# A two-layer decoder trunk in f32: the experts computed densely from streamed tables instead of gathered row by row

## The chip, the core and the metric

The kernel runs on one core of one Trainium2 chip. The core has TensorE (PE, matmuls), VectorE (DVE), ScalarE (ACT), GpSimd (POOL) and a queue engine (SP) that issues DMAs. The metric is the device time of one execution in microseconds. Everything is float32.

## The reference

The input is 256 tokens of width 1024. Each of the two layers is a token mixer and then an expert mixer, each with an RMS norm ahead and a residual addition behind. The mixer of layer 0 is stick-breaking attention (8 heads) beside gated linear attention (4 heads); that of layer 1 is a chunked spatial gating unit. A last RMS norm ends it. The part that the change is about is the expert mixer:

```
q = (h @ w_q).reshape(T, 8 heads, 2, 128)
scores = einsum('thpd,hpnd->thpn', q, subkeys)          # 128 keys per half
top_s, top_i = top_k(scores, 16)
cand = top_s[..., 0, :, None] + top_s[..., 1, None, :]  # 16 x 16 pairs
best_s, pos = top_k(cand, 16);  gate = softmax(best_s)
idx = top_i0 * 128 + top_i1 (at pos)                    # one of 16384 experts
act = gelu(einsum('td,tkd->tk', x, u_tab[idx]))         # 8 x 16 = 128 per token
out = einsum('tk,tkd->td', gate * act, v_tab[idx])
```

So each token picks 128 of 16384 experts. An expert is a row of 1024 in table u and a row of 1024 in table v. Both tables of a layer are 64 MiB each.

## The kernel before, in words

Tokens lie on the 128 partitions, in two blocks of 128 (b = 0, 1). The residual is x, the normed input h, its transpose hT. A list, PLAN, names all stages in one order by hand; every engine walks it (walk) and does its own part of each stage, so the list sets the order of the work on each engine. PSUM has eight banks: four accumulators (acc, two halves of 512 columns for each block) and four work banks that are claimed in turn (claim_bank) and released by the engine that copies them out. Weights come in chunks of 1024 by 512, in two halves of 1 MB, into one of nine places in on-chip memory that weight_rooms picks beforehand.

The experts of a layer and block are 128 gather steps. In step k GpSimd issues an indirect DMA (line 686) that fetches for each token the u and v rows of its k-th expert, 128 x 8 KB, into one of eight slots of ring. VectorE multiplies the u half with h and sums (line 1229); ScalarE takes gelu of the sum, multiplies it by the gate and writes it on the diagonal of a 128 x 128 matrix (lines 875 to 878); PE multiplies that diagonal with the v half, two matmuls of 512 columns, and adds to acc, which was started with x (lines 1572 and 1580). Then the slot is free again.

gather_with lays the stages of other work between the gather steps: while the experts of (layer 0, block 0) are gathered, the rest of the layer-0 mixer for block 1, the queries (query_tile, line 1367), key scores (line 1562) and rankings (TOPK) of the other heads are done; the layer-1 mixer of block 0 (trunk_for: ZPROJ through tall, line 1350; MIXG, MIXT, MIXO through sgu_out, line 1382) runs between the gather steps of (0, 1), that of block 1 between those of (1, 0). Only the first part, up to the ranking of the first head at about 146 us, runs with no gathers beside it: norm, transposes (line 1295), PROJQK (wide, line 1339), PROJV, attention, GLA, OUT of block 0 (line 1543).

Ranking one head of one block on VectorE takes the best 16 of 128 keys for each half (max, index, replace, max, index), the 16 x 16 sums, the best 16 of these, and two picks by one-hot products (lines 1078 to 1135).

The end, FINISH, takes the norm of the last block straight from acc and stores it.

Of the kernel before, what the change touches and what calls it, by code (L numbers as in the profile page):

```python
# [22 lines left out]
SLOTS = 8  # L23
STEPS = NE
PARTS = 4
PHEADS = PH // PARTS
PQ = 2 * PHEADS
WB = 4

BATCHES = 6
# [7 lines left out]
LAST_COL = 11  # L41
VNORM_COL = 14


def banks_of(kind, args):
    return {"TRANSPOSE": lambda: 2 * len(args[0]), "PROJQK": lambda: 4, "PROJV": lambda: NBLK,
            "RANK": lambda: 1, "ALPHA": lambda: 1, "GQ": lambda: 1, "GK": lambda: 1, "GG": lambda: 1, "GV": lambda: 1,
            "KD": lambda: 2, "GS": lambda: NBLK, "KV": lambda: 2 if args[0] == 0 else 1, "SOUT": lambda: 1,
            "GLAREAD": lambda: 1, "GLAT": lambda: 1,
            "VEC": lambda: 2, "VVEC": lambda: 2,  # L50
            "QPROD": lambda: 1, "QDOT": lambda: 1,
            "ZPROJ": lambda: 1, "MIXG": lambda: 1, "MIXT": lambda: 1, "MIXO": lambda: 1,
            }.get(kind, lambda: 0)()

TAKES = {"HTAKE": "TRANSPOSE", "STAKE": "SOUT", "GLATAKE": "GLAT", "QTAKE": "QPROD", "DTAKE": "QDOT", "QMORE": "QPROD", "ZMORE": "ZPROJ", "OMORE": "MIXO",
         "ZTAKE": "ZPROJ", "GTAKE": "MIXG", "TTAKE": "MIXT", "OTAKE": "MIXO"}
PIECES_OF = {"QMORE": 4, "ZMORE": 2, "OMORE": 2}


def first_chunk_holds(layer, m):

    return layer == 0 and m == 0


def chunks_of(kind, args):

    if kind == "QPROD":
        layer, b, m, heads = args  # L70
        return int(layer == 1 or (b == 0 and not first_chunk_holds(layer, m)))
    if kind in ("GG", "GV"):
        return int(kind == "GG" and args[0] == 0)
    return {"PROJQK": 2, "PROJV": 1, "GQ": 1, "WOUT": 2, "ZPROJ": 1, "MIXO": 2}.get(kind, 0)
# [21 lines left out]
N_ROOMS = 9
TK_PARTS = 6


def gather_with(layer, b, *schedules):  # L100

    behind = {}
    for step, stage in (entry for schedule in schedules for entry in schedule):
        behind.setdefault(step, []).append(stage)
    out, at = [("ACC", layer, b)], 0
    for step in range(STEPS):
        if step in behind or step + 1 == STEPS:
            out.append(("GATHER", layer, b, at, step + 1))
            out += behind.get(step, [])
            at = step + 1  # L110
    return out


def transposed(norm, *blocks):
    return [("TRANSPOSE", blocks, norm), ("HTAKE", blocks, norm)]


def scored(layer, b, m, heads):

    q = (layer, b, m, heads)  # L120
    return [("QPROD", *q)] + [("QMORE", *q, i) for i in range(1, 2 * len(heads))] + [("QTAKE", *q), ("QDOT", *q)]


def projected(at, layer, b, m, gap=2):

    q = (layer, b, m, ALL)
    steps = [int(at + gap * i) for i in range(TILES)]
    done = steps[-1] + 1
    return ([(steps[0], ("QPROD", *q))] + [(steps[i], ("QMORE", *q, i)) for i in range(1, TILES)]
            + [(done, ("QTAKE", *q)), (done + 1, ("QDOT", *q)), (done + 3, ("DTAKE", *q))])  # L130


def ranked_now(layer, b, hd):

    out = [("TOPK", layer, b, hd, part) for part in range(TK_PARTS)]
    return out[:4] + [("GEXP", layer, b, hd)] + out[4:]


def ranked(at, layer, b, hd, gap=1):

    out = [(at + gap * part, ("TOPK", layer, b, hd, part)) for part in range(TK_PARTS)]
    return out[:4] + [(at + gap * 4, ("GEXP", layer, b, hd))] + out[4:]


def normed(at, name, b):

    vec = [(at + 1, ("VEC", name, b))] if name in GAINS else []
    return [(at, ("NORM", name, (b,)))] + vec + [(at + 1, ("NMEAN", name, b)), (at + 2, ("NSCALE", name, b))]


def normed_now(name, *blocks):

    return [("NORM", name, blocks)] + [(part, name, b) for b in blocks for part in ("NMEAN", "NSCALE")]


def mixed(at, b, k):

    return [(at, ("MIXG", b, k)), (at + 2, ("GTAKE", b, k)), (at + 3, ("MIXT", b, k)), (at + 5, ("TTAKE", b, k))]


def trunk_for(b, gap, order, between={}):

    out = [(0, ("QKEYS", 1))] if b == 0 else []
    out += [(1, ("ADD", 0, b))] + normed(2, "mix1", b) + [(5, ("TRANSPOSE", (b,), "mix1")), (6, ("HTAKE", (b,), "mix1"))]
    at = 7
    for j in order:
        steps = [int(at + gap * q) for q in range(Z_PIECES)]
        out += [(steps[0], ("ZPROJ", b, j))] + [(steps[q], ("ZMORE", b, j, q)) for q in range(1, Z_PIECES)]
        end = steps[-1]
        at += gap * Z_PIECES  # L170
        out += [(end + 1, ("ZTAKE", b, j))]
        if j == 7:
            out += [(end + 2, ("VNORM", b)), (int(at), ("VVEC", b, 0)), (end + 4, ("VMEAN", b)), (end + 5, ("VSCALE", b, 0))]
        elif j < 4:
            if j == 0:
                out += [(int(at), ("VVEC", b, 1)), (int(at) + 1, ("VSCALE", b, 1))]
            if order[0] == 4:
                out += mixed(end, b, j)
            elif j == 0:
                for i, k in enumerate((2, 3, 0)):  # L180
                    out += mixed(int(at) + 2 + 2 * i, b, k)
            elif j == 1:
                out += mixed(end + 1, b, j)
        if j in between:
            out += projected(at, 1, *between[j], gap)
            at += gap * TILES
    for n in range(2):
        steps = [int(at + gap * q) for q in range(O_PIECES)]
        out += [(steps[0], ("MIXO", b, n))] + [(steps[q], ("OMORE", b, n, q)) for q in range(1, O_PIECES)]
        at += gap * O_PIECES  # L190
        out += [(steps[-1] + 2, ("OTAKE", b, n))]
    at = steps[-1] + 2
    out += normed(at + 1, "ffn1", b) + [(at + 4, ("TRANSPOSE", (b,), "ffn1")), (at + 5, ("HTAKE", (b,), "ffn1"))]
    return sorted(out + projected(at + 5, 1, b, 0, 1.5) + ranked(at + 14, 1, b, 0), key=lambda entry: entry[0])

# [1458 lines left out]
```

## Time and profile before

| | |
|---|---|
| runs of the kernel | 1610.34, 1610.89, 1612.07 us; median 1610.89 |
| the profiled execution | span 1611.4 us from first to last instruction; the profile holds no other time of it |
| PE | 1434.2 us busy, 89% |
| DVE, ACT, POOL | 61%, 41%, 41% |
| DMA | 626.57 MB moved, mean 389 GB/s |
| chain that ended last | PE 42%, DMA 33%, DVE 10%, ACT 6% |

A row of the profile names the line, the engine, the operation, what is written and read, how many there are, the busy time and the mean of one. Neighbouring matmuls overlap in time, so the mean of one is longer than the distance from one to the next. A busy share is the share of time in which an engine had at least one instruction running.

### The profile page before, as it was taken

How to read it: one execution, taken by the hardware profiler on the slowest of the kernel's cores; microseconds unless marked ns; L12 is line 12 of the kernel's file. 1: busy time of each engine (PE TensorE's matmuls, PEld its weight loads, DVE VectorE, ACT ScalarE, POOL GpSimd, SP SyncE). 2: the span in 40 equal slices, each digit the busy share in tenths (PEclk: the TensorE clock that was granted, in tenths of full speed). 3: DMA queues.
4: the chain of work that ended last, by engine and by line, in shares of the span. 5: the costliest groups of instructions: out<-in, count | busy, mean ns of one | idle time of the engine just before them, and what ended most of it. 6: DMA issues, size and time to landing. Idle time of an engine off the chain costs nothing.

```text
span 1611.4 us, 14849 instructions
## 1 busy us (share of the span) xinstructions
PE 1434.2 (89%) x4450; PEld 706.0 (44%) x4450; DVE 980.2 (61%) x2487; ACT 668.2 (41%) x1841; POOL 654.7 (41%) x535
## 2 busy tenths in 40 slices
PE   7999989999957998998988999999899889797776
PEld 6546455465412433443343545445335345342222
DVE  1226578758748756753347756566556778777744
ACT  1514544534525334442244534343334454444433
POOL 1001344444434333353345333333344544556673
PEclk9999999999989999999999999999999999999999
DMA  5443999999999999999999999999999999999996
GB/s 212 158 155 129 422 421 422 421 421 421 421 422 421 393 423 421 421 422 421 422 419 407 422 421 421 421 422 373 423 421 409 422 420 401 421 421 421 421 421 280
DMA packets 86656, 626.57 MB, mean 389 GB/s; under 512 B 9760, under 2 KB 9904, under 8 KB 10672
## 3 DMA queue, kind: packets, MB, share of 16 engines
q0 software_dynamic: 73728, 536.90, 80.6%
q1 hardware_dynamic: 12672, 88.45, 13.5%
q8 instruction: 35, 0.57, 0.1%
q14 instruction: 45, 0.37, 0.1%
q10 hardware_dynamic: 176, 0.28, 0.1%
HBM read 624.54 MB, written 1.05 MB: 388 GB/s over the span
## 4 chain that ended last, share of the span: by engine, by line
PE 42%; DMA 33%; DVE 10%; ACT 6%; issue 4%; POOL 3%; SPq 0%; POOLq 0%; DVEq 0%; ACTq 0%
DMA ring<-in_peer_uv,experts 33%; PE acc L1580 22%; DVE ring L1229 6%; PE work L1367 5%; PE work L1350 5%; POOL ring L686 3%; PE work L1339 3%; PE work L1382 2%; PE acc L1543 1%; ACT diag L878 1%; ACT gelus L876 1%; ACT L875 1%; PE work L1434 1%; ACT gelus L875 1%; ACT L869 1%
## 5 line engine op out<-in xcount | busy, mean ns | idle before, releaser
L1580 PE MATMUL acc<-ring,diag 128*128 128x512 f32 x2048 | 979.0, 612 | 158.7 <-ACT diag L878 156.6
L686 POOL DMA_INDIRECT ring<-in_peer_uv,experts x512 | 645.3, 1260 | 845.1 <-PE acc L1580 700.3
L1229 DVE CUSTOM_DVE_ANT_0 ring<-ring,h 128x1024 f32<-128x1024 f32 x512 | 624.9, 1226 | 440.4 <-DMA ring<-in_peer_uv,experts 427.8
L1580 PEld LDWEIGHTS acc<-ring,diag 128*128 128x128 f32 x2048 | 367.7, 191 | 687.5 <-ACT diag L878 349.5
L875 ACT ACTIVATE gelus<-dots 128x1 f32<-128x1 f32 x512 | 103.2, 201 | 694.5 <-DVE dots L1229 693.9
L878 ACT ACTIVATE diag<-ident,gelus 128x128 f32<-128x128 f32 x512 | 205.5, 401 | 16.7
L876 ACT ACTIVATE gelus<-gelus,gates 128x1 f32<-128x1 f32 x512 | 150.8, 295 | 16.6
L1350 PE MATMUL work<-weights,hT 128*128 128x512 f32 x192 | 88.1, 592 | 0.0
L1367 PEld LDWEIGHTS work<-hT,weights 128*128 128x128 f32 x576 | 69.8, 192 | 16.3 <-issue 16.3
L1367 PE MATMUL work<-hT,weights 128*128 128x128 f32 x576 | 70.1, 275 | 0.0
L1350 PEld LDWEIGHTS work<-weights,hT 128*128 128x128 f32 x192 | 36.2, 191 | 43.1 <-issue 43.0
L875 ACT ACT_TABLE_LOAD x41 | 52.6, 1283 | 0.7
L1350 PE MATMUL work<-more,hT 128*128 128x512 f32 x104 | 49.1, 594 | 0.0
L1339 PE MATMUL work<-hT,weights 128*128 128x256 f32 x192 | 43.5, 389 | 1.1 <-DMA weights<-in_ab_w_in 1.1
L1229 DVE DVE_READ_ACCUMULATOR2_ANT dots<- 128x1 f32 x512 | 42.2, 82 | 0.0
L1339 PEld LDWEIGHTS work<-hT,weights 128*128 128x128 f32 x192 | 37.6, 196 | 7.2 <-issue 1.9
L869 ACT ACT_TABLE_LOAD x31 | 39.8, 1283 | 0.5
L665 POOL TENSOR_SCALAR_AFFINE_SELECT more<-more 128x512 f32<-128x512 f32 x2 | 1.3, 630 | 88.1 <-ACT more L825 88.1
L1367 PEld LDWEIGHTS work<-hT,z 128*128 128x128 f32 x256 | 31.0, 192 | 7.2 <-issue 6.2
L1367 PE MATMUL work<-hT,z 128*128 128x128 f32 x256 | 31.6, 275 | 0.8 <-ACT hT L728 0.8
L1350 PEld LDWEIGHTS work<-more,hT 128*128 128x128 f32 x104 | 19.9, 193 | 24.5 <-issue 24.5
L1543 PE MATMUL acc<-weights,mixT 128*128 128x512 f32 x64 | 29.5, 595 | 0.8 <-DVE mixT L1181 0.8
(211 smaller groups left out, 898.3 us busy)
## 6 DMA issues: line engine op xcount, KB each, us to landing
weights<-in_c_w_in SPq DMA_DIRECT2D x14, 1024.0 KB, 9.1
more<-in_c_w_in SPq DMA_DIRECT2D x11, 1024.0 KB
weights<-in_ab_w_in SPq DMA_DIRECT2D x10, 1024.0 KB, 5.2
weights<-in_peer_w_q SPq DMA_DIRECT2D x10, 1024.0 KB, 9.2
ring<-in_peer_uv,experts POOLq DMA_INDIRECT x512
weights<-in_ab_w_out SPq DMA_DIRECT2D x4, 1024.0 KB, 5.2
weights<-in_c_w_out SPq DMA_DIRECT2D x4, 1024.0 KB, 12.2
scores<-in_c_w_out SPq DMA_DIRECT2D x4, 1024.0 KB
```

The costliest lines, as they stand in the source:

```text
L686: pool.indirect_dma_start(ring[:, t % SLOTS, :], None, uv_rows, bass.IndirectOffsetOnAxis(ap=experts[:, b, step:step + 1], axis=0))\
L869: nc.scalar.activation(g, g, ACT.Exp).then_inc(gate_exp, 1)
L875: link(nc.scalar.activation(gelus[:, k:k + 1], dots[:, k:k + 1], ACT.Gelu))
L876: link(nc.scalar.activation(gelus[:, k:k + 1], gelus[:, k:k + 1], ACT.Copy, scale=gates[:, b, step:step + 1]))
L878: nc.scalar.activation(diag[:, k, :], ident[:, :], ACT.Copy, scale=gelus[:, k:k + 1])\
L1229: nc.vector.tensor_tensor_reduce(out=ring[:, k, 0:D], in0=ring[:, k, 0:D], in1=h[:, b, :], scale=1.0, scalar=0.0, op0=ALU.mult, op1=ALU.ad ...
L1339: last = nc.tensor.matmul(dst, wt[k][:, t * P:(t + 1) * P], hT[:, k, cols], start=(k == 0), stop=(k == KT - 1))
L1350: last = nc.tensor.matmul(w[:, :], src[:, k, b * P:(b + 1) * P], wt[k], start=(k == 0), stop=(k == KT - 1))
L1367: last = nc.tensor.matmul(w[:, i * P:(i + 1) * P], wt[k][:, t * P:(t + 1) * P], hT[:, k, b * P:(b + 1) * P], start=(k == 0), stop=(k == KT ...
L1382: last = nc.tensor.matmul(w[:, :], mixT1[:, kh * KT + k % KT, :], wt[k % KT], start=(k == 0), stop=(k == 2 * KT - 1))
L1543: last = nc.tensor.matmul(acc[2 * b + n][:, :], mixT[:, k, b * P:(b + 1) * P], wt[k], start=(k == 0), stop=(k == KT - 1))
L1580: last = nc.tensor.matmul(acc[2 * b + n][:, :], diag[:, k, :], ring[:, k, D + n * CH:D + (n + 1) * CH], start=False, stop=True, skip_group ...
```

## The change

The gathers are gone. A layer's experts are done for both blocks in one pass over all 16384 experts, in 64 pairs of first keys (PAIRS; a pair is 2 x 128 experts):

- Queries and key scores for both blocks at once, head by head (16 matmuls of 256 columns, 4 of 128).
- U: one load of 1 MB brings 256 rows of u, transposed on the host; 16 matmuls of 256 columns give the dot products of 256 experts with 256 tokens; ScalarE writes their gelu into cells, which has one value per expert and token (128 partitions x 128 x 256, 128 KB a partition).
- Ranking as before, but the picks are done for four heads at once, and the result stays as numbers (sel): first key, second key, gate of the 128 picks of a token. They are transposed (SELT).
- W: for each token a 128 x 128 matrix of gates is made on PE from two one-hots, one of them times the gate. Four tokens (a quad) fill one bank. VectorE makes the one-hots (1024 elements, three buffers), GpSimd multiplies by the gate, PE does four matmuls of 128 columns, VectorE multiplies the cells that exist already by it, ScalarE copies it into the cells whose dot products come later. The quads of block 0 lie between the U pairs 14 to 21, four per pair, those of block 1 between 40 to 47 (WINDOWS). Dot products that come during a window are kept aside and multiplied in later (MERGE, late products on GpSimd).
- V: one load of 1 MB brings 256 rows of v; 8 matmuls of 512 columns add cells times rows to acc, for both blocks.
- The mixers of both layers run by themselves, each stage for both blocks, ahead of the queries; the sum in acc is also the source of the next norm, and x is copied from it behind the scaling.
- All weights and tables pass through one ring of four slots of 1 MB, issued in order by SP; the rooms are gone. Most other tiles lie in cells while it is free.

The core of the diff (gate_quad runs on GpSimd; norm_scale, hot_quad and gate_cells on VectorE; build_quad, expert_rows and U on PE):

```diff
-SLOTS = 8
-STEPS = NE
+SLOTS = 4
+PAIRS = NK // 2
+QUAD = 4
+QUADS = P // QUAD
+WINDOWS = ((14, 22), (40, 48))
+EXP_AT = (11, 37)
+HOTS = 3
+TEMPS = 2
...
+def experts(layer):
+    out = []
+    for hd in range(PH):
+        out += [("QPROD", layer, hd)]
+        if hd:
+            out += [("QTAKE", layer, hd - 1), ("QDOT", layer, hd - 1), ("DTAKE", layer, hd - 1)]
+    out += [("QTAKE", layer, PH - 1), ("QDOT", layer, PH - 1), ("DTAKE", layer, PH - 1)] + ranked(layer, 0)
+    for u in range(PAIRS):
+        out += [("U", layer, u)]
+        for b, (first, end) in enumerate(WINDOWS):
+            if u == EXP_AT[b]:
+                out += [("GEXP", layer, b)]
+            if u == first - 1:
+                out += [("SELT", layer, b)]
+            if first <= u < end:
+                each = QUADS // (end - first)
+                out += [("W", layer, b, q) for q in range((u - first) * each, (u - first + 1) * each)]
+            if u == end - 1:
+                out += [("MERGE", layer, b)] + (ranked(layer, 1) if b == 0 else [])
+    out += [("UEND", layer), ("ACC", 2 * layer + 1)]
+    for v in range(PAIRS - TAIL):
+        out += [("V", layer, v, (0, 1))]
+        if layer and v == 20:
+            out += [("VEC",)]
+    for b in range(NBLK):
+        out += [("V", layer, v, (b,)) for v in range(PAIRS - TAIL, PAIRS)]
+    return out
+
+PLAN = (mixers0() + [("WARM",)] + normed("ffn0") + experts(0) + [("WARM",)] + normed("mix1") + mixers1() + [("WARM",)]
+        + normed("ffn1") + experts(1) + [("WARM",)] + normed("final") + [("FINISH",)])
...
+            def gate_quad(layer, b, q):
+                n = quad_at(layer, b, q)
+                k = n % HOTS
+                pool.wait_ge(hot_ready, n + 1)
+                pool.tensor_tensor(hots[:, k, 0], hots[:, k, 0],
+                                   selT[:, 2, QUAD * q:QUAD * (q + 1)].unsqueeze(2).to_broadcast([P, QUAD, P]),
+                                   ALU.mult).then_inc(hot_gated, 1)
...
+            def norm_scale(name, b):
...
+                for half in range(2):
...
+                        nc.vector.tensor_scalar(h[:, b, cs], src, scale[:, k:k + 1], None, ALU.mult).then_inc(h_ready, 1)
+                if name in PHASE_OF and name != "final":
                     for half in range(2):
+                        last = nc.vector.tensor_copy(x[:, b, half * CH:(half + 1) * CH], norm_source(name, b, half))
+                    last.then_inc(x_ready, 1)
...
+            def hot_quad(layer, b, q):
+                n = quad_at(layer, b, q)
+                if n >= HOTS:
+                    dve.wait_ge(w_full, n - HOTS + 1)
+                shape = [P, 2, QUAD, P]
+                nc.vector.tensor_tensor(hots[:, n % HOTS], counts[:, :].unsqueeze(1).unsqueeze(1).to_broadcast(shape),
+                                        selT[:, 0:2, QUAD * q:QUAD * (q + 1)].unsqueeze(3).to_broadcast(shape),
+                                        ALU.is_equal).then_inc(hot_ready, 1)
+
+            def gate_cells(layer, b, q):
+                n = quad_at(layer, b, q)
+                c1, t0 = 2 * WINDOWS[b][0], b * P + q * QUAD
+                dve.wait_ge(w_full, n + 1)
...
+                own = cells[:, 0:c1, t0:t0 + QUAD]
+                nc.vector.tensor_tensor(own, own, halves(acc[n % 4], QUAD)[:, :, 0:c1].rearrange("p t c -> p c t"),
+                                        ALU.mult).then_inc(w_mult, 1)
...
+            def build_quad(layer, b, q):
+                n = quad_at(layer, b, q)
+                pe.wait_ge(hot_gated, n + 1)
...
+                if n >= 4:
+                    pe.wait_ge(w_copied, n - 3)
+                w = acc[n % 4]
+                for r in range(QUAD):
+                    last = nc.tensor.matmul(w[:, r * P:(r + 1) * P], hots[:, n % HOTS, 1, r, :], hots[:, n % HOTS, 0, r, :],
+                                            start=True, stop=True)
+                last.then_inc(w_full, 1)
+
+            def expert_rows(slot, layer, v, blocks):
+                rows = await_slot(slot).rearrange("p (c d) -> p c d", c=2)
...
+                for b in blocks:
+                    for c in range(2):
+                        for n in range(2):
+                            last = accumulate(b, n, cells[:, 2 * v + c, b * P:(b + 1) * P], rows[:, c, n * CH:(n + 1) * CH])
...
+                elif kind == "U":
+                    rows = await_slot(slot).rearrange("p (c k e) -> p c k e", c=2, k=KT)
+                    w = claim_bank(pe, bank)
+                    for c in range(2):
+                        for k in range(KT):
+                            last = nc.tensor.matmul(w[:, c * T:(c + 1) * T], rows[:, c, k, :], hT[:, k, :],
+                                                    start=(k == 0), stop=(k == KT - 1))
+                    last.then_inc(full[bank % WB], 1)
```

## Rows read from the trace of the kernel before

**Rows 1.** Page: busy time of the engines, and the 40 slices.
```profile
PE 1434.2 (89%) x4450; PEld 706.0 (44%) x4450; DVE 980.2 (61%) x2487; ACT 668.2 (41%) x1841; POOL 654.7 (41%) x535
...
PEclk9999999999989999999999999999999999999999
DMA  5443999999999999999999999999999999999996
GB/s 212 158 155 129 422 421 422 421 421 421 421 422 421 393 423 421 421 422 421 422 419 407 422 421 421 421 422 373 423 421 409 422 420 401 421 421 421 421 421 280
```

**Rows 2.** Stretches: length, busy of five engines, granted clock, DMA share, GB/s.
```profile
150.00:1560.00 1410.00, 1260.29 (x3801) 601.33 (x3800) 916.52 (x2341) 599.34 (x1695) 619.78 (x499) 0.99 1.01 417
450.00:480.00 30.00, 16.47 (x24) 5.17 (x24) 12.29 (x33) 5.39 (x18) 7.93 (x7) 0.83 1.01 422
```

**Rows 3.** DMA queues, and issues with median us from issue to landing.
```profile
DMA packets 86656, 626.57 MB, mean 389 GB/s; under 512 B 9760, under 2 KB 9904, under 8 KB 10672
...
q0 software_dynamic: 73728, 536.90, 80.6%
...
weights<-in_c_w_in SPq DMA_DIRECT2D x14, 1024.0 KB, 9.1
...
z<-in_c_w_out SPq DMA_DIRECT2D x4, 1024.0 KB, 15.4
```

**Rows 4.** Groups by line: busy us, mean ns, idle before and its releaser.
```profile
L1580 PE MATMUL acc<-ring,diag 128*128 128x512 f32 x2048 | 979.0, 612 | 158.7 <-ACT diag L878 156.6 <-issue 0.4
```

**Rows 5.** Timeline, two of the last gather steps: start us, length us.
```profile
1599.11 1.98 PE L1580 MATMUL acc<-ring,diag 128*128 128x512 f32 x4 [0.49 <-ACT diag L878]
...
1601.58 1.98 PE L1580 MATMUL acc<-ring,diag 128*128 128x512 f32 x4 [0.48 <-ACT diag L878]
```

**Rows 6.** Timelines of PE and of ACT, 8 to 44 us.
```profile
11.94 29.48 PE L1339 MATMUL work<-hT,weights 128*128 128x256 f32 x128 [1.08 <-DMA weights<-in_ab_w_in]
...
20.73 0.60 ACT L766 ACTIVATE ring<-work 128x512 f32<-128x512 f32 x1 [13.22 <-PE work L1339]
27.64 0.60 ACT L766 ACTIVATE ring<-work 128x512 f32<-128x512 f32 x1 [6.31 <-PE work L1339]
41.52 1.55 ACT L774 ACTIVATE ring<-work 64x256 f32<-64x256 f32 x4 [13.28 <-PE work L1339]
```

**Rows 7.** Timeline at 137 us, and the chain of waits at 45 us.
```profile
137.08 7.03 PE L1434 MATMUL work<-ring,hT 128*128 128x512 f32 x16
...
45.23 13.73 PE work L1350 x32
```

**Rows 8.** Timeline at 144 us: query matmuls of 128 columns.
```profile
143.95 3.73 PE L1367 MATMUL work<-hT,z 128*128 128x128 f32 x32
```

**Rows 9.** Groups by line and shape, on DVE and POOL.
```profile
L1229 DVE CUSTOM_DVE_ANT_0 ring<-ring,h 128x1024 f32<-128x1024 f32 x512 | 624.9, 1226 | 440.4 <-DMA ring<-in_peer_uv,experts 427.8 <-issue 4.2 <-DVE h L959 0.6
...
L1113 DVE TENSOR_TENSOR scores<-digitf,digits 128x256 f32<-128x256 f32 x64 | 26.9, 421 | 0.1
...
L665 POOL TENSOR_SCALAR_AFFINE_SELECT more<-more 128x512 f32<-128x512 f32 x2 | 1.3, 630 | 88.1 <-ACT more L825 88.1
...
L638 POOL MEMSET ring<- 128x2048 f32 x1 | 1.8, 1796 | 0.0
...
L1065 DVE TENSOR_TENSOR z<-z,stick_masks 128x512 f32<-128x512 f32 x2 | 1.4, 692 | 0.1
```

**Rows 10.** Timeline, end of the output matmuls, norm, first query matmul.
```profile
117.42 7.13 PE L1543 MATMUL acc<-weights,mixT 128*128 128x512 f32 x16 [0.78 <-DVE mixT L1181]
...
130.42 3.65 PEld L1367 LDWEIGHTS work<-hT,z 128*128 128x128 f32 x32 [0.99 <-ACT hT L728]
```

**Rows 11.** Timeline, the last matmuls of the span.
```profile
1604.03 1.98 PE L1580 MATMUL acc<-ring,diag 128*128 128x512 f32 x4 [0.47 <-ACT diag L878]
```

**Rows 12.** Stretch of four us and the timeline in it.
```profile
462.00:466.00 4.00, 3.59 (x4) 0.57 1.02 424
...
462.13 3.59 PE L1580 MATMUL acc<-ring,diag 128*128 128x512 f32 x4 [2.88 <-ACT diag L878]
```

More of the change, by code:

```diff
@@ L40 @@
 N_COLS = VNORM_COLS + SGW // P
[L41 to L74, printed above, removed]
+NORMS = ("mix0", "ffn0", "mix1", "ffn1", "final")
+HT_GAINS = {"mix0": MIX_COLS, "mix1": MIX_COLS + KT, "ffn0": GAIN_COLS, "ffn1": GAIN_COLS + KT}
+PHASE_OF = {"ffn0": 0, "mix1": 1, "ffn1": 2, "final": 3}
+BATCHES = 6
+STICK_BANK = (0, 1, 2, 3, 0, 1)
+Z_ORDER = (4, 5, 6, 7, 0, 1, 2, 3)
 def in_batch(i):
@@ L114, in transposed @@
[L114 to L130, printed above, removed]
@@ L133, in ranked_now @@
[L133 to L148, printed above, removed]
@@ L151, in normed_now @@
[L151 to L171, printed above, removed]
-        if j == 7:
[L173 to L194, printed above, removed]
@@ L250, with banks_of, slots_of @@
-IDS_ORDER = {stage[1:]: k for k, stage in enumerate(s for s in PLAN if s[0] == "GEXP")}
-Place = namedtuple("Place", "bank chunk x_writes banks")
+def banks_of(kind, args):
+    return {"TRANSPOSE": 2, "PROJQK": 4, "PROJV": 2, "RANK": 1, "ALPHA": 1, "GQK": 2, "GV": 2, "GG": 2, "KD": 2, "GS": 2,
+            "KV": 3, "SOUT": 1, "GLAREAD": 1, "GLAT": 1, "QPROD": 1, "QDOT": 1, "SELT": 1, "U": 1, "VEC": 2,
+            "ZPROJ": 2, "MIXG": 1, "MIXT": 1}.get(kind, 0)
+def slots_of(kind, args):
+    if kind == "V":
+        return int(args[2][0] == 0)
+    if kind == "QPROD":
+        return 2 * (args[1] % 2 == 0)
+    return {"PROJQK": 4, "PROJV": 2, "GQK": 2, "GV": 2, "GG": 2, "OUT": 2, "ZPROJ": 2, "MIXO": 2, "U": 1}.get(kind, 0)
@@ new lines, in mixers1 @@
+def mixers1():
+    out = [("VVEC",)]
+    for j in Z_ORDER:
+        out += [("ZPROJ", j), ("ZTAKE", j)]
+        if j == 7:
+            out += [("VNORM",)]
+        if 1 <= j < 4:
+            out += [("MIXG", j - 1, b) for b in range(NBLK)]
+        if j == 1:
+            out += [("ACC", 2)]
+        if 2 <= j < 4:
+            out += [("MIXT", j - 2, b) for b in range(NBLK)]
+    out += [("MIXO", 0)] + [("MIXG", 3, b) for b in range(NBLK)] + [("MIXT", 2, b) for b in range(NBLK)]
+    out += [("MIXO", 1)] + [("MIXT", 3, b) for b in range(NBLK)] + [("MIXO", 2), ("MIXO", 3)]
+    return out
@@ new lines, in walk, with counted_slots @@
+        yield kind, args, Place(bank, at)
+        bank += banks_of(kind, args)
+        slot += slots_of(kind, args)
+BANKS = {(_kind, *_args): _at.bank for _kind, _args, _at in walk()}
+def counted_slots():
+    order = []
+    for kind, args, at in walk():
+        if kind in ("PROJV", "GV", "GG", "ZPROJ"):
+            order.append(at.slot)
+        elif (kind == "OUT" and args[0] == 0) or (kind == "MIXO" and args[0] < 3):
+            order += [at.slot, at.slot + 1]
+        elif kind == "V" and 1 in args[2] and args[1] < PAIRS - 1:
+            order.append(at.slot)
+    return {slot: i + 1 for i, slot in enumerate(order)}
```

1521 lines of the change are left out of this document (673 added, 848 removed).

## The prediction

> **What bounds the kernel now.** I read the slices of the page first. After the first tenth of the span the DMA row stands at 9 and the GB/s row at about 421, while PE is nearly as full [rows 1]. The table of stretches says the same in one line: from 150 to 1560 us the DMA share is 1.01 at 417 GB/s, and PE is busy 1260 of 1410 us [rows 2]. The queues say what is moved: 536.90 of 626.57 MB are gathered rows [rows 3]. So DMA is the bound and sets the pace: two gather steps at the very end stand 2.46 us apart [rows 5], and 1.05 MB (536.90 over 512) in 2.46 us is 426 GB/s. But PE stands right behind it, and a change that trades bytes for matmuls has to be priced on PE.
>
> **How PE's work is counted.** The gather loop has 512 steps of two 512-column matmuls, 1024 in all, and its row counts 2048 [rows 4]; the 16 matmuls per bank of PROJQK (four banks, 64 matmuls) are counted as 128 [rows 6]. So each f32 matmul is two records on PE; a transpose is one. I therefore take durations from wall time, which holds whatever a record is:
> - 16 matmuls of 256 columns fill one bank; ScalarE takes the first at 20.73, the second at 27.64 and the fourth at 41.52 [rows 6]. That is 6.91 and twice 6.94 us for 16, 0.432 us each. (The first bank took 8.8 us, weights still landing.)
> - 8 matmuls of 512 columns: 16 records in 7.03 us, and 16 matmuls of PROJV in 13.73 us [rows 7]; without the last one's tail (0.16 us) 6.87 us for 8, 0.859 us each.
> - 16 matmuls of 128 columns: 32 records in 3.73 us, 3.57 without the tail [rows 8], 0.223 us each.
>
> The mean of one (612 ns in rows 4) is no rate: neighbours overlap.
>
> **The change, part by part.**
>
> *Bytes.* The gathers go (536.90 MB). Each layer now streams both tables whole: 2 x 2 x 16384 x 1024 x 4 B = 268 MB, as 256 loads of 1.05 MB; the weights are some 62 MB. Together 330 MB, little over half. A load must come every 6.9 us, when the trace shows 421 GB/s, 2.5 us for one. Four slots give a load 20 us from its slot's release to its use, and the slowest median landing is 15.4 us under full load (most 5 to 9) [rows 3]. DMA is off the path.
>
> *V on PE is not less.* Before, 1024 matmuls of 512 columns with a diagonal matrix; after, 64 pairs x 8 per layer, again 1024. Per layer 64 x 6.87 = 440 us.
>
> *U on PE is new.* The dot products were a VectorE instruction under the DMA; now each pair of first keys takes 16 matmuls of 256 columns. Per layer 64 x 6.91 = 442 us.
>
> *W on PE is new.* 64 quads per layer, four 128-column matmuls each: 64 x 0.89 = 57 us.
>
> *Queries* become both-block matmuls: per head 16 of 256 columns and 4 of 128, 6.91 + 0.89 = 7.8 us, 62 us per layer, now on the path, and 1 us for the last copy.
>
> *Stalls in the W windows.* In each of the 16 window pairs of a layer PE does U, then four quads of 0.89 us. Only three one-hot buffers stand ready. The fourth needs VectorE (cells product, then 1024 elements of is_equal) and GpSimd's product of 512 after the first quad is done. The VectorE rows give 425 and 692 ns for 256 and 512 elements [rows 9], so 1.22 us for 1024 and 0.3 to 0.5 for the cells product. The trace has no two-input product on GpSimd: the lower end is its one-input select of 512, 0.63 us, the upper its largest instruction, 1.80 us for 2048 [rows 9]; I take twice the select, 1.26, as it is the nearest row and there are two inputs. With four hand-overs of 0.1, the fourth is ready 3.4 us after the first quad's end and PE wants it after 1.8: 1.6 us lost, between 1.0 and 2.1. Per layer 16 x 1.6 = 26 us (16 to 34). VectorE's ranking is hidden: all its work outside the dot products is 980.2 - 624.9 = 355 us [rows 1, 9], so under 89 us per block and layer; U gives 97 us of cover before the first window and 18 x 6.9 = 124 between the two. Were it bare, it would cost up to 89 us each time, four times. ScalarE's gelu and cell copies (0.6 us for 512 [rows 6]) lie under the 12 us of a window pair; the late products of GpSimd (one of 512 per 6.9 us) too.
>
> The Trainium skill ("GPSIMD Engine Reference", Elementwise, side-by-side cycle accounting) gives GpSimd 2.6 cycles per element for two f32 inputs; by it 512 elements would be an estimated 1.1 us plus dispatch and the stall 1.5 us, no other sum. The Trainium skill ("SBUF — State Buffer", Who interferes with whom) adds that a VectorE instruction with two SBUF inputs and a GpSimd one that reads SBUF shut each other out. No row here shows that.
>
> Worked through with rows only: if the two alternate, a quad takes 1.22 + 1.26 = 2.5 us, four of them 10 us, and a window pair has 6.91 + 3.56 + 1.6 = 12.1. It fits, as long as GpSimd's product stays under some 1.8 us; beyond that it is the first rival below.
>
> *ACC* of x by ident, four 512-column matmuls: 3.4 us. A layer of experts: 62 + 1 + 442 + 57 + 26 + 3.4 + 440 = 1032 us.
>
> *Layer 0's mixers.* The last output matmul of block 0 stands at 124.4 us [rows 10]. The old kernel still had to do, or did under gathers: OUT of block 1 13.7, the second GV 6.9, four STICKZ 3.9, four STICKE 5.2, KV, SOUT, GLAREAD, GLAT of block 1 7.0, ACC 3.4: 40 us more at the rates above. So the new one ends at 165; the order has changed, stalls may move by 10 either way.
>
> *Layer 1's mixers* come from under the gathers onto the path: ZPROJ 16 banks x 6.87 = 110, MIXO 64 x 0.859 = 55, MIXG 6.9, MIXT 3.6, VVEC 3.6, ACC 3.4, waits 3: 185 us.
>
> *Norms between stages.* Before, from the last matmul at 124.5 to the first query matmul at 130.4 was 5.9 us [rows 10], mostly filled. Now, for block 1 after the last matmul: square of a half 0.8 (0.6 for 512 elements and the read of the sum [rows 6]), root and reciprocal 0.6, two scalings 1.4, two copies of x 1.4 and four hT products 2.8 (0.69 for each 512 elements [rows 9]), hand-overs 1: 8 us. VectorE does the copies ahead of the hT products, so they are on the path. PE is mostly idle in them. After 2.88 us of idling the trace shows a granted clock of 0.57 over 4 us, near the 1.2 GHz level, and four records at 3.59 us [rows 12] instead of 1.98 [rows 5]; so 2 us more: 10 each. At mix1 VVEC fills 3 of it: 7. The final one: the trace has 5.4 us from the last matmul's end to the end of the span [rows 11]; with both scalings on VectorE 6.
>
> **Sum.** 165 + 10 + 1032 + 7 + 185 + 10 + 1032 + 6 = 2447, say **2450 us**. The profile shows nothing outside its span, and the span of before (1611.4) is 0.5 us above the runs' median, so nothing is added. That is 52% slower: DMA's bound falls to 330 MB / 0.421 = 784 us, but PE, which was at 89%, gets 884 + 114 us of new matmuls, and the layer-1 mixers no longer share time with anything.
>
> **Rivals.**
> 1. *GpSimd and VectorE set the windows' pace.* At 3.9 us for GpSimd's product, or with the strided PSUM reads of the cells product and copy costing as much, a quad takes 5.1 us, a window pair 20.4 instead of 12.1: 32 x 8.3 = 266, so 2710 us. For it: no row of such an operation. Against: 1.26 us would have to be wrong by three. 0.07.
> 2. *The loads don't stream.* One outstanding at a time at the 9.1 us landing [rows 3]: 256 x 2.2 = 563, so 3010 us. Against: the queue's rate before. 0.03.
> 3. *The clock.* In 450 to 480 us it was 0.83 [rows 2]. At 0.83 through 2300 us of matmuls: +470, 2920 us. Against: there PE was half idle, waiting for a diagonal; everywhere else it is about 1.00, and the new stages leave PE no gaps. 0.02. A mean of 0.97 (+70) is inside the range.
> 4. *Faster, by one pass.* If the two records per matmul became one for the expert stages (other operand layout), U, V, W and queries would halve: 2 x (442 + 440 + 57 + 62)/2 = 1001 less, 1446 us. It decides from 837 us of those 1001 on. For it: only that the records are double. Against: all tiles stay f32, and the pairs stand for U's shape too [rows 6]. 0.02.
> 5. *Time follows the bytes.* 296 MB fewer at 0.417 is 710 us less: 900 us. The Trainium skill ("SBUF — State Buffer", A bandwidth-pool intuition that's wrong) says that HBM is almost always the end-to-end bottleneck; by that rule this would be the outcome, and the trace of before agrees with it at 417 GB/s. Against, from rows: a pair of U takes PE 6.9 us and its bytes 2.5; PE's new stages alone are over 1800 us. The point from which it decides is a pair under 2.5 us. 0.01.
>
> **How the numbers follow.** Forecast 0.84, rivals 1 to 5: 0.07, 0.03, 0.02, 0.02, 0.01, and no change 0.01 for two errors that cancel. Slower by over 0.2% (a measurement of this kernel can't tell less) is forecast and rivals 1 to 3: 0.96; faster 0.03; same 0.01. The range: below, windows without stall (-20), shorter norms (-10), mixers (-10) give 2407; above, POOL at its upper end (+16), mixers +15, clock 0.97 (+70), unseen hand-overs at 256 pairs of 0.15 us (+38) give 2586. So 2405 to 2590; it holds about 0.82.
>
> **What would show it.** Right: PE near 97% with some 11,000 records; U groups of 32 records 6.9 us apart and V groups of 16 records 6.9; DMA share near a third at 135 to 150 GB/s; the chain that ended last almost all PE, U and V lines about 36% each; in the windows PE waits for GpSimd's product in every fourth quad, about 1.6 us; gaps of 8 us at the norms. Wrong: PE waiting for `ring` from DMA, a U or V pair well off 6.9 us, waits before each quad and not each fourth, layer 0's mixers ending past 180 us.

## The result, and the profile after

The kernel after takes 2464.7 us (median; 2457.3 to 2469.5), against 1611.1 us before (four runs, one more than in the table ahead): a ratio of 1.529, 95% interval 1.527 to 1.532, 53% slower. The forecast was 2450 us in a range of 2405 to 2590. The profiled execution has a span of 2467.8 us; it is the longest of the four runs (2469.5), so differences of spans come out up to 5 us larger than those of medians. The comparison below is made with it.

The page of the kernel after, its first line, the busy times, the slices of the DMA engines, the chain that ended last by engine, the two largest groups of matmuls, and the loads of U:

```profile
span 2467.8 us, 21250 instructions
PE 2384.7 (97%) x8990; PEld 1608.3 (65%) x8990; DVE 548.4 (22%) x1317; ACT 258.3 (10%) x557; POOL 308.5 (12%) x237
...
DMA  5323432343244444444443424423432434444442
DMA packets 46638, 333.37 MB, mean 135 GB/s; under 512 B 5312, under 2 KB 5456, under 8 KB 6352
...
PE 94%; DVE 3%; POOL 2%; issue 1%; ACT 0%; DMA 0%; DVEq 0%; ACTq 0%
...
L1104 PE MATMUL acc<-ring,cells 128*128 128x512 f32 x2240 | 962.6, 592 | 0.0
L1317 PE MATMUL work<-hT,ring 128*128 128x256 f32 x4096 | 900.1, 382 | 0.0
...
ring<-in_peer_u SPq DMA_DIRECT2D x128, 1024.0 KB, 4.8
```

Set beside [rows 1, 3]: the DMA row, at 9 through nine tenths of the span before, now stands at 2 to 4 behind its first slice, and the traffic fell from 626.57 to 333.37 MB. PE went from 89% of a 1611 us span to 97% of one of 2468 us, 950 us more of busy time. DMA is 0% of the chain, and PE never waits for a load of the ring. L1104 (V and the output matmuls) and L1317 (U) never idled (0.0), and a load lands in 4.8 us at the median where the same size took 9.1 to 15.4 under the gathers [rows 3].

The stretches of the kernel after (length, busy time of PE, PEld, DVE, ACT, POOL, granted clock, DMA share, GB/s): queries, U before the first window, window of block 0, window of block 1, V, the norm between the layers:

```profile
174.56:241.18 66.62, 65.17 (x321) 57.76 (x322) 40.24 (x160) 8.96 (x15) 0.00 (x0) 0.96 0.29 107
241.18:338.00 96.82, 96.82 (x452) 85.20 (x451) 19.89 (x65) 12.60 (x19) 0.00 (x0) 1.00 0.44 155
338.00:445.14 107.14, 92.84 (x515) 83.42 (x514) 51.50 (x63) 21.83 (x49) 53.82 (x32) 0.94 0.26 89
569.50:664.10 94.60, 86.23 (x516) 78.09 (x515) 59.05 (x63) 16.65 (x50) 61.02 (x41) 1.00 0.29 101
774.70:1217.60 442.90, 442.90 (x1035) 196.08 (x1034) 3.08 (x7) 4.44 (x11) 1.26 (x1) 1.00 0.43 151
1217.60:1232.00 14.40, 8.96 (x50) 8.17 (x49) 5.25 (x9) 2.23 (x4) 2.34 (x3) 0.76 0.54 204
```

In the chain that ended last, U's first fourteen pairs and V of layer 0 stand each as one piece (start, length):

```profile
241.18 96.69 PE work L1317 x448
...
778.06 439.48 PE acc L1104 x1024
```

Two things stand out. U alone and V alone fill PE whole at full clock. And the two windows of a layer, each eight pairs of U with their four quads, are not alike: 107.1 us for block 0, 94.6 for block 1, and the granted clock is 0.94 in the first. The timelines show why. Start, length, engine and line, idle time before and its releaser, first in block 0's window:

```profile
344.95 2.84 PE L1204 MATMUL acc<-hots 128*128 128x128 f32 x24
...
347.53 5.11 POOL L478 TENSOR_TENSOR hots<-hots,selT 128x512 f32<-128x512 f32 x3 [2.14 <-DVE hots L943]
347.55 1.22 DVE L943 TENSOR_TENSOR hots<-counts,selT 128x1024 f32<-128x1024 f32 x1
...
349.72 1.94 PE L1204 MATMUL acc<-hots 128*128 128x128 f32 x8 [1.92 <-POOL hots L478]
...
351.45 7.99 PE L1317 MATMUL work<-hT,ring 128*128 128x256 f32 x32
```

and then in block 1's:

```profile
576.53 2.84 PE L1204 MATMUL acc<-hots 128*128 128x128 f32 x24
...
579.33 1.04 POOL L478 TENSOR_TENSOR hots<-hots,selT 128x512 f32<-128x512 f32 x1 [2.30 <-DVE hots L943]
579.56 1.89 DVE L943 TENSOR_TENSOR hots<-counts,selT 128x1024 f32<-128x1024 f32 x1
...
580.42 1.16 PE L1204 MATMUL acc<-hots 128*128 128x128 f32 x8 [1.05 <-POOL hots L478]
...
581.41 7.07 PE L1317 MATMUL work<-hT,ring 128*128 128x256 f32 x32
```

In both, three quads (24 records) run from the buffers that stand ready and the fourth waits for GpSimd's product (L478), as foretold. The two fall apart in who comes first. In block 1 GpSimd starts at 579.33, ahead of VectorE's next one-hot at 579.56; it takes 1.04 us and VectorE's instruction grows from 1.22 to 1.89. In block 0 VectorE's cells product before the one-hot is shorter (112 elements, not 320), the two start at 347.53 and 347.55, VectorE's takes its bare 1.22 us, and PE gets the product at 349.72 only, 2.19 us after GpSimd began on it. The wait is 1.92 us, not 1.05. Here the fourth quad's records then take 1.94 us instead of 1.16 and the next U group 7.99 instead of 7.07.

That slower piece does not follow every long wait. The next pair of the same window waits as long, and its matmuls are at full speed. Its fourth quad, and the stretches of about 7 to 10 us behind the two waits (columns as above):

```profile
364.05 1.16 PE L1204 MATMUL acc<-hots 128*128 128x128 f32 x8 [1.93 <-POOL hots L478]
...
349.70:359.30 9.60, 9.58 (x41) 8.50 (x42) 3.07 (x3) 0.50 (x1) 3.98 (x3) 0.82 0.01 2
364.00:371.60 7.60, 7.55 (x39) 6.78 (x40) 2.88 (x3) 0.50 (x1) 4.95 (x3) 1.00 0.00 0
```

In the window of block 0 seven of the eight waits are of the long kind (1.92 or 1.93 us; the last is 0.83), and behind four of the seven the granted clock is lower and U takes 7.7 to 8.4 us instead of 6.91; in layer 1 it is again four of seven. None of the short waits is followed by a slower U. So in this run the low clock came only behind long waits, and which of the long ones bring it is open.

### The profile page after: what moved, and what is told of

It reads as the page before. It is cut to its first block, busy times and chain, and to the rows that moved or that the text cites. A ratio compares the mean times of both kernels' runs of the same rounds, so it can differ in the third digit from the quotient of the medians.

```text
span 2467.8 us, 21250 instructions
## 1 busy us (share of the span) xinstructions
PE 2384.7 (97%) x8990; PEld 1608.3 (65%) x8990; DVE 548.4 (22%) x1317; ACT 258.3 (10%) x557; POOL 308.5 (12%) x237
## 2 busy tenths in 40 slices
DMA packets 46638, 333.37 MB, mean 135 GB/s; under 512 B 5312, under 2 KB 5456, under 8 KB 6352
## 3 DMA queue, kind: packets, MB, share of 16 engines
HBM read 330.94 MB, written 1.05 MB: 135 GB/s over the span
## 4 chain that ended last, share of the span: by engine, by line
PE 94%; DVE 3%; POOL 2%; issue 1%; ACT 0%; DMA 0%; DVEq 0%; ACTq 0%
PE acc L1104 39%; PE work L1317 36%; PE work L1083 6%; PE work L1096 6%; PE acc L1204 3%; POOL hots L478 2%; DVE hots L943 1%; PE work L1309 1%; PE acc L1278 1%; PE work L1054 1%; DVE cells L954 0%; PE work L1353 0%; PE acc L1344 0%; DVE hT L970 0%; PE acc L1165 0%
## 5 line engine op out<-in xcount | busy, mean ns | idle before, releaser
L1104 PE MATMUL acc<-ring,cells 128*128 128x512 f32 x2240 | 962.6, 592 | 0.0
L1317 PE MATMUL work<-hT,ring 128*128 128x256 f32 x4096 | 900.1, 382 | 0.0
L1317 PEld LDWEIGHTS work<-hT,ring 128*128 128x128 f32 x4096 | 783.0, 192 | 106.6
L1104 PEld LDWEIGHTS acc<-ring,cells 128*128 128x128 f32 x2240 | 425.2, 190 | 533.3 <-issue 533.3
L478 POOL TENSOR_TENSOR hots<-hots,selT 128x512 f32<-128x512 f32 x128 | 203.9, 1615 | 757.2 <-DVE hots L943 757.2
L943 DVE TENSOR_TENSOR hots<-counts,selT 128x1024 f32<-128x1024 f32 x128 | 191.1, 1498 | 47.2 <-ACT selT L698 47.2
L1204 PE MATMUL acc<-hots 128*128 128x128 f32 x1024 | 132.0, 283 | 45.4 <-POOL hots L478 45.4
L1083 PE MATMUL work<-hT,ring 128*128 128x256 f32 x704 | 161.5, 391 | 2.5 <-DVE hT L970 2.5
L1204 PEld LDWEIGHTS acc<-hots 128*128 128x128 f32 x1024 | 125.0, 196 | 53.1 <-POOL hots L478 51.4
L1096 PE MATMUL work<-ring,hT 128*128 128x512 f32 x352 | 152.1, 592 | 0.2 <-issue 0.2
L1083 PEld LDWEIGHTS work<-hT,ring 128*128 128x128 f32 x704 | 137.2, 197 | 22.9 <-DVE hT L970 3.6
L492 POOL TENSOR_TENSOR cells<-cells,temps 128x256 f32<-128x256 f32 (+1 forms) x84 | 95.1, 1133 | 409.8 <-ACT temps L589 224.3
```

The costliest lines, as they stand in the source:

```text
L478: pool.tensor_tensor(hots[:, k, 0], hots[:, k, 0], selT[:, 2, QUAD * q:QUAD * (q + 1)].unsqueeze(2).to_broadcast([P, QUAD, P]), ALU.mult). ...
L492: pool.tensor_tensor(own, own, temps[:, k, :, 0:width], ALU.mult).then_inc(temp_used, 1)
L943: nc.vector.tensor_tensor(hots[:, n % HOTS], counts[:, :].unsqueeze(1).unsqueeze(1).to_broadcast(shape), selT[:, 0:2, QUAD * q:QUAD * (q + ...
L1083: last = nc.tensor.matmul(w[:, i % 2 * T:(i % 2 + 1) * T], wt[k][:, t * P:(t + 1) * P], hT[:, k, :], start=(k == 0), stop=(k == KT - 1))
L1096: last = nc.tensor.matmul(w[b][:, :], hT[:, kk, b * P:(b + 1) * P], wt[:, k, :], start=(kk == 0), stop=(kk == KT - 1))
L1104: return nc.tensor.matmul(acc[2 * b + n][:, :], lhs, rhs, start=False, stop=final, skip_group_check=True)
```

## The experiments

Two theories stood against each other. Mine: PE's f32 matmuls in U, V and W are the time; the bytes are free; the windows add some 50 us by the wait for the fourth one-hot. Against it: that something else (the loads, the one-hots' making, an order of events) sets the pace and PE only fills it.

**half_u.** U multiplies only half of the 1024 features with its keys, so half of U's products are left out.

```diff
-                        for k in range(KT):
+                        for k in range(KT // 2):
...
```

> Left out: half of the U products, each dot product sums over 512 of the 1024 model columns. Theory (PE's f32 columns set the time): 1024 of 2048 matmuls of 256 columns go, at 0.432 us each: 442 us less than the dense kernel, about 2023 us; in the windows the three U-free microseconds may bring back some waits for the one-hots, up to 2 us in 32 pairs. Rival (streaming sets the pace of the U stage, or the time follows the bytes): the same bytes, so no change, 2465 us.

Measured: 2044.3 us, the median of two runs that lie 16 us apart (2036.1 and 2052.4). That is 420 us under the kernel after; by the profiled spans (2034.4, the shorter run, against 2467.8) it is 433. 1024 matmuls of 0.432 us are 442, so U's PE time is the kernel's time almost one for one, and the expected 2023 was 21 us too low. In the profiled run 9 us are missing from the 442. U's cover got thinner: between the windows of layer 0, with VectorE's ranking in the chain, 68.7 us pass (361.10 to 429.75), where eighteen halved pairs of U are 62.2, and in the windows the making of the one-hots sets the pace. Its chain of waits (start, length) in the window of block 0:

```profile
299.35 3.46 PE work L1317 x16
305.22 2.15 POOL hots L478
308.56 3.46 PE work L1317 x16
```

A window pair is 9.2 us here (308.56 - 299.35), against 3.46 + 3.56 = 7.0 us of matmuls: with half of U in it, making four one-hots takes longer than PE's work, and GpSimd stands in the chain of every pair.

**half_bytes.** Each load of a table pair brings only the first half of it; the matmuls read what is in the slot.

```diff
-                    load(at.slot, peer_u[args[0], args[1]], filled(bank))
+                    load(at.slot, peer_u[args[0], args[1]][:, 0:D], filled(bank))
...
```

(and the same for `peer_v`)

> Left out: the second half of each load of the two tables (the slot keeps what it held), so 134 of 333 MB are not moved, and the matmuls are the same. Theory: a load was hidden three times over, no change, 2465 us within 5. Rival (time follows the bytes, or a load's landing paces the pairs): 134 MB at 0.421 are 319 us less, 2146 us, or anything clearly under 2460.

Measured: 2465.3 us, ratio to before 1.529 (1.526 to 1.532), the kernel after to within 0.6 us. Its page:

```profile
DMA packets 46638, 199.15 MB, mean 81 GB/s; under 512 B 5312, under 2 KB 5456, under 8 KB 39120
```

134 MB fewer moved nothing. The bound of before, bytes, is gone altogether in this kernel.

**gather_half.** The kernel before, gathering 4 KB per token and step instead of 8: the row of U is fetched and serves as the row of V too, so V's rows are left out. It asks whether bytes bound the kernel before, and what stands behind them.

```diff
-                            ring[:, t % SLOTS, :], None, uv_rows,
+                            ring[:, t % SLOTS, D:2 * D], None, u_rows,
...
```

(the dot product reads the row from there too)

> The gather kernel, where each indirect DMA fetches 4 KB a token instead of 8: the u row serves as v row too (left out: the v table). Matmuls and dot products are the same. Theory (DMA paced the gather kernel, PE stood right behind): the bytes fall by 268 MB, 637 us of DMA time, but PE's matmuls (about 1350 us of columns at the measured rates, plus the start's waits) stop it at 1400 to 1480 us. Rival (the chain from landing over the dot product, gelu and diagonal to PE paced it): within 2% of 1611.

Measured: 1453.3 us, ratio 0.902 (0.900 to 0.903). Its page:

```profile
PE 1380.2 (95%) x4450; PEld 713.9 (49%) x4450; DVE 968.0 (67%) x2487; ACT 659.6 (45%) x1841; POOL 604.2 (42%) x535
```

and its stretch from 150 us on (columns as above):

```profile
150.00:1400.00 1250.00, 1198.76 (x3773) 602.30 (x3772) 897.97 (x2331) 585.09 (x1678) 570.72 (x491) 1.00 0.77 260
```

Bytes did bound it, and not the number of packets: the gathers are 73728 packets in both kernels [rows 3]. But 268 MB fewer, 640 us at 417 GB/s, gave back only 158 us before PE (95%) took over. With the f32 matmuls as they were, fewer bytes could give little more than this: PE's 1434 us of before [rows 1] stood right behind the DMA bound, and the dense form added to them.

**split_u.** The second half of a pair's U is put between its second and third quad, so that the one-hots are made under it.

```diff
...
                 elif kind == "W":
+                    if args[2] % 4 == 2:
+                        key_dots(w, rows, 1).then_inc(full[u_bank % WB], 1)
                     build_quad(*args)
```

> In the window pairs PE does the first 8 of the 16 U matmuls, two quads, the other 8, two quads. Nothing is left out. Theory: the waits before each fourth quad go, and the low clock behind them in block 0's windows: a window of 8 pairs falls from 107 and 95 us to 8 x (6.91 + 3.56) = 84, in all 68 us less, 2397 us. Rival (VectorE's one-hots and GpSimd's gate product shut each other out, 1.22 + 1.6 us a quad): a window pair can't be under 4 x 2.82 = 11.3 us, so windows of 90 us and 42 us less, 2423 us, with PE still waiting for GpSimd.

Measured: 2410.5 us (2410.2 to 2410.7), 54 us less than the kernel after; by the profiled spans (2408.8) 59. Its four runs lie within 0.5 us, those of the kernel after within 12. The chain in its first window:

```profile
338.89 3.94 POOL hots L478 x2
344.02 3.46 PE work L1197 x16
349.26 3.46 PE work L1197 x16
```

and that window's stretch:

```profile
334.00:422.60 88.60, 86.98 (x527) 79.53 (x526) 49.63 (x63) 19.89 (x49) 45.37 (x32) 1.00 0.28 97
```

Halves of U now follow each other every 5.24 us, so a pair takes 10.48: 6.91 + 3.56 and nothing more, in both blocks, at a clock of 1.00. From 13.4 and 11.8 us that saves 16 x 2.9 + 16 x 1.3 = 68 us, as expected, and the rival's 11.3 us a pair falls. The total still missed the expected 2397 by 13 us, and by 9 in the difference of the profiled spans. The chain shows these 9: at the start of each of the four windows the first two one-hots have only half a U to be made under, and PE waits for them (GpSimd's 3.94 us; in the first window, between 336.46, the start of the first half, and 343.86, the start of the second, 7.40 us pass instead of 5.24). 68 - 4 x 2.2 = 59. The stall is thus settled as the wait for the fourth one-hot, and the 45.4 us of waits in the kernel after are not its whole price. The other 23 of the 68 us stand in PE's busy time in the table of stretches. It is 6.6 us longer in block 0's window than in block 1's (92.84 against 86.23), 13 us in two layers, where the clock was lower. And even at full clock it is 86.2 us for eight pairs whose matmuls are 8 x 10.47 = 83.8, so breaking the stream of matmuls costs 2.4 us a window, 10 in all.

**gate_on_vector.** Whether it is GpSimd's share in the chain that costs: the gates' product is done on VectorE, right behind its is_equal, and GpSimd leaves the windows.

```diff
...
+                dve.wait_ge(hot_ready, n + 1)
+                nc.vector.tensor_tensor(hots[:, n % HOTS, 0], hots[:, n % HOTS, 0],
+                                        selT[:, 2, QUAD * q:QUAD * (q + 1)].unsqueeze(2).to_broadcast([P, QUAD, P]),
+                                        ALU.mult).then_inc(hot_gated, 1)
```

> The dense f32 kernel, the gate product of each quad moved from GpSimd to VectorE behind the one-hot, nothing left out. Theory (the wait before each fourth quad is the one-hot, then GpSimd's product, which VectorE's next one-hot shuts out or is shut out by; in block 0's windows 1.9 us of wait also lower TensorE's clock): the product takes VectorE 0.69 us, the fourth quad waits 0.75 to 0.95 us instead of 1.9 and 1.3, the clock stays at full, and the windows fall from 107 and 95 us to about 90 and 91: 41 us less, 2424 us. Rival (two engines in parallel are worth more than the shutting out costs): VectorE's 2.2 to 2.4 us a quad lengthen the wait, windows at 107 or over, 2465 us or more.

Measured: 2427.9 us (2426.9 to 2428.7), 4 over the expected 2424 and 37 under the kernel after by the medians; the profiled span of 2426.9 is 41 under its. Its chain, first in block 0, then in block 1:

```profile
338.29 6.91 PE work L1319 x32
349.48 6.91 PE work L1319 x32
...
586.60 6.91 PE work L1319 x32
598.00 6.91 PE work L1319 x32
```

Its waits:

```profile
PE acc L1206 <- DVE hots L945: 17.5, 32, 0.7
```

The stretch of block 0's window:

```profile
338.30:427.70 89.40, 85.90 (x513) 77.77 (x513) 64.88 (x95) 21.55 (x49) 0.00 (x0) 1.00 0.31 106
```

A pair is 11.2 us in block 0 and 11.4 in block 1; the wait is 17.5 instead of 45.4 us, every U group 6.91, the clock 1.00. The saving is 16 x 2.2 + 16 x 0.4 = 42 us by the pairs, of which 28 are waits; the other 14 went with the clock, as every U group and every fourth quad of block 0 is again as short as elsewhere. Doing one engine's work on another that was already in the same chain made the chain shorter.

**half_width.** A version meant to beat both: split_u, with U's and V's operands rounded to two bytes. The tables still stream in four bytes; ScalarE casts U's loads, VectorE V's, into buffers of their own. This changes the precision of the products, not their number.

```diff
...
+                        nc.scalar.activation(narrow[:, k % 4, :], ring[:, n % SLOTS, :], ACT.Copy).then_inc(u_cast, 1)
...
+                    nc.vector.tensor_copy(narrow[:, v % 4, :], ring[:, n % SLOTS, :]).then_inc(v_cast, 1)
```

> On top of the split windows: the operands of U and V (normed input, both tables' rows, cells) are narrowed to bfloat16 on chip, ScalarE casting each u load and VectorE each v load; queries, key scores, ranking and one-hots stay f32, and bytes and matmul counts stay. Theory (the f32 form's price per column set the time): one record per matmul at a quarter of the time, so a U pair falls from 6.91 us of PE to about 1.8 and a V pair from 6.87 to 1.8; then ScalarE's cast and gelu (1.9 + 0.7) pace U at 2.6 us, the load (2.5) paces V, VectorE and GpSimd pace the windows at 9 to 10 us a pair: 305 us of U and 162 of V per layer, about 1460 us in all, faster than the gather kernel. Rival (the matmul count, weight loads of 0.19 us each, or hand-overs per pair set it): a U pair keeps at least 16 x 0.19 = 3.0 us and a V pair 1.5, or more, and the sum stays above 1611.

Measured: 1425.5 us (1424.5 to 1426.2), ratio to before 0.885 (0.883 to 0.886). Its page (engines, groups by line):

```profile
PE 1130.5 (79%) x5918; PEld 732.6 (51%) x5918; DVE 742.8 (52%) x1445; ACT 489.9 (34%) x687; POOL 267.7 (19%) x237
...
L1053 DVE CAST cells<-ring 128x2048 bf16<-128x2048 f32 x128 | 158.4, 1238 | 226.7 <-DMA ring<-in_peer_v 226.7
...
L720 ACT ACTIVATE cells<-ring 128x2048 bf16<-128x2048 f32 x128 | 243.8, 1907 | 13.0 <-ACTq L608 5.2
```

the timeline in U, in a window and in V:

```profile
253.71 1.91 PE L1224 MATMUL work<-cells 128*128 128x256 bf16 x16 [0.61 <-issue]
256.23 1.91 PE L1224 MATMUL work<-cells 128*128 128x256 bf16 x16 [0.61 <-issue]
...
303.87 1.04 POOL L488 TENSOR_TENSOR hots<-hots,selT 128x512 f32<-128x512 f32 x1 [1.16 <-DVE hots L961]
303.89 2.09 DVE L961 TENSOR_TENSOR hots<-counts,selT 128x1024 f32<-128x1024 f32 x1
...
306.07 1.04 POOL L488 TENSOR_TENSOR hots<-hots,selT 128x512 f32<-128x512 f32 x1 [1.16 <-DVE hots L961]
...
603.68 1.90 PE L1131 MATMUL acc<-cells 128*128 128x512 bf16 x8 [0.59 <-DVE cells L1053]
606.15 1.90 PE L1131 MATMUL acc<-cells 128*128 128x512 bf16 x8 [0.58 <-DVE cells L1053]
```

and the stretch of V:

```profile
530.00:691.00 161.00, 124.25 (x536) 48.20 (x536) 79.43 (x64) 5.57 (x8) 6.04 (x4) 1.00 1.01 419
```

A bf16 matmul is one record, and 16 of 256 columns take 1.9 us where f32 took 6.9. With PE's price down by 3.6 the other bounds show one by one: V runs at 2.47 us per pair, the pace of the loads (DMA share 1.01, 419 GB/s); U at 2.52, the pace of ScalarE's cast (1.91) and gelu (0.58), with the loads right behind; the windows at 2.20 us per quad, the alternation of VectorE and GpSimd. Between the windows VectorE's ranking is no longer covered: from 385 to 440 us PE is busy 25.3 of 55 us, at a granted clock of 0.72. So in V the bytes bind again, as they did before. The time is 35 us under the expected 1460; U with its windows takes 289 us in layer 0 (241.65 to 530.70), where 305 were expected.

**half_width_w.** The same with one-hots, their comparison rows and gates in two bytes and six one-hot buffers instead of three.

> As the one before, and the one-hots, the transposed picks and the gates in them in bfloat16, six one-hot buffers instead of three. Theory: VectorE's one-hot of 1024 and GpSimd's product pace the windows of the one before; if two-byte operands halve VectorE's instruction, a window pair falls from 9 to about 5.5 us (then GpSimd or ScalarE's 4.7), 4 x 8 x 3.5 = 112 us less, about 1350. Rival (these instructions cost per element whatever its width): a window pair stays at 9 to 10 us and the time within 20 us of the one before.

Measured: 1409.6 us (1407.8 to 1411.3), ratio 0.875 (0.873 to 0.876), the fastest of all. The first theory gave 1350 us and fell; the rival's time, within 20 us of the run before, held. The tile `hots` in this kernel (duration in ns min/median/max):

```profile
L962 DVE TENSOR_TENSOR hots<-counts_b,selT x128: 1218/1874/2061, 287.2 to 1197.7; 128x1024 bf16<-128x1024 bf16 x128
L489 POOL TENSOR_TENSOR hots<-hots,selT x128: 1034/2017/2021, 288.5 to 1202.8; 128x512 bf16<-128x512 bf16 x128
```

Neither instruction is faster undisturbed: 1218 and 1034 ns, where the f32 forms of half_width have minima of 1216 and 1032. Halving the bytes did nothing for them. Where the 16 us under the run before come from is not shown, as width and number of buffers were changed at once.

## Why the prediction was right, point by point

By the profiled span, 2467.8 us against a sum of 2447:

- *What bounds it.* That DMA goes off the path and PE's matmuls are the time: shown by half_bytes (no change for 134 MB fewer) and, for U, by half_u (420 us by the medians, 433 by the spans, for 442 us of matmuls). V was not halved; that PE sets its pace is read from its stretch, in which PE never idles, and from half_width, where a pair of V falls from 6.87 to 2.47 us.
- *The rates.* U 6.91 us per pair (the chain: 96.69 us for fourteen), V 439.5 for 440, queries 64.1 for 63 (66.6 less 2.5 for the slower first group, which is counted with the norm), all from wall times in rows of before. U and V are 36% and, with the output matmuls in the same line, 39% of the chain. The count of PE records was mis-added: 8990, not 11,000; the durations did not rest on it. One row was misread without effect: VectorE's 256 elements are 421 ns, not 425.
- *Mixers.* Layer 0's end at 166.8 for 165; layer 1's take 182.7 for 185, the later stages having nothing to share PE with, as said.
- *Norms.* 7.7 and 8.0 us until the first query matmul, and 2.5 and 1.8 more in the first query group: 10.2 and 9.8 for 10 each. Between the layers 13.9 us less 3.6 of VVEC is 10.3 for 7: no allowance was made there for the low clock (0.76 in that stretch). The end took 5.2 for 6.
- *The mis-sized term: stalls in the windows.* The wait was sized at 1.6 us in every pair, 51 us in all. The mechanism held, every fourth quad, and the sum of the waits is 45.4 us over 32 (us in total, times, longest):

```profile
PE acc L1204 <- POOL hots L478: 45.4, 32, 1.9
```

But a window pair took 13.4 us in block 0 and 11.8 in block 1, 12.6 on average where the prediction had 12.1. Per layer 201.7 us against 193.6: these 8 us, twice, are most of the 21 us by which the sum fell short. That the mean wait, 1.42 us, came near 1.6 is partly chance: GpSimd's product was sized 0.2 us too long, and the time in which VectorE shuts it out, 1.1 us in seven of eight pairs of block 0, was left out. What the prediction put at nothing is the work behind the wait: 10 us of broken stream and 13 of lower clock against 6 us of waits too many. In split_u all of it goes, and in gate_on_vector 28 us of waits and 14 with the clock. The lower end of the range was mislabelled: windows without any stall would be 51 us less, not 20; 20 is the stall at its lower bound of 1.0 us.

- *The rule on shared access.* The prediction gave the exclusion of VectorE and GpSimd no cost, as no row of before showed it. The rows of after and of half_width do: a 1.22 us one-hot becomes 2.1 when GpSimd's 1.04 us lies in it, and a quad takes 2.20 us, near the sum of 1.22 and 1.04. By the Trainium skill ("SBUF — State Buffer", Who interferes with whom) a VectorE instruction with two SBUF inputs contends with a GpSimd one that reads SBUF, and the trace agrees. GpSimd's product was taken at 1.26 us; it is 1.04 undisturbed.
- *The rivals.* The pace by GpSimd and VectorE (2710): no, four quads at 2.20 us are 8.8, under 12; it does bind where U is halved or narrowed. Loads that don't stream (3010): no, PE has no wait on `ring`. The clock at 0.83 throughout: no, 0.94 at worst in a stage of the experts, though 0.82 over single pairs. One pass (1446): not in f32. half_width has one record per matmul with two-byte operands; that it lands near, at 1425, is chance, as its matmuls of U and V got faster by 3.6 and not by two, and other engines pace it. The bytes (900): no. The Trainium skill ("SBUF — State Buffer", A bandwidth-pool intuition that's wrong) names HBM as the usual bound end to end; the dense f32 kernel at 135 GB/s speaks against it, the V stage of half_width at 419 GB/s for it.

## What to carry to other kernels

When a change trades bytes for matmuls, price the matmuls by wall time in the type in which they run, and look how far behind the DMA bound PE already stands: here PE's 89% left 158 us to win, and the dense form added some 1000 us of f32 matmuls. At about a quarter of that price, with two-byte operands, the dense form was 12% faster than the f32 gathers. No run tries the gather kernel with two-byte operands, so this does not show which form is better there, nor at which price of a matmul the two are even. Where three engines hand a small buffer round, put work between the hand-overs rather than in front of them, and keep two engines that exclude each other out of the same short chain (54 and 37 us here).

## What the runs showed of the hardware that was not expected

- The mean duration of an instruction on VectorE or GpSimd is not its cost where the two exclude each other. The one-hot (L943) has a mean of 1498 ns and GpSimd's product (L478) of 1615, against 1.22 and 1.04 us undisturbed: the time shut out is counted in.
- Two instructions that start 0.02 us apart on those engines (347.53 and 347.55) or 0.23 (579.33 and 579.56) end in opposite orders. Of the 12.5 us by which the windows of the two blocks differ, the waits are 5.9 (14.3 against 8.4 us of idle PE), and the other 6.6 went with the clock. That the shorter VectorE instruction ahead decides the order is read from two timelines and was not tried by itself.
- In the window where PE idled 1.92 us before seven of eight fourth quads the mean granted clock was 0.94, between the levels of 1.2 and 2.4 GHz. It was made of stretches behind single waits, 0.82 behind four of them and 1.00 behind the others. Waits of 1.05 and of 0.7 us at the same place went with 1.00.
- In half_width_w the clock over block 0's window (290 to 346 us) was 0.59, much nearer to the 1.2 GHz level than to the other, and the kernel was still the fastest: VectorE and GpSimd were busy all of the 56 us and PE 35.7, so PE was not the pace.
- A comparison of 1024 elements and a product of 512 took the same time in two bytes as in four, while VectorE's cast of 2048 elements from four bytes to two took 1238 ns, hardly more than that comparison of half as many elements.
